# Moving rows of a three-layer float32 kernel at unlike byte places modulo 256

## The diff under test

A row of `acts0` becomes 568 floats (2272 bytes) in place of 576 (2304 bytes), a row of the rings 516 floats (2064 bytes) in place of 512 (2048 bytes). Each array still begins at the weights' place modulo 256, but its rows don't: the rows of `acts0` step by 224 bytes modulo 256 and those of the rings by 16.

```diff
-ROW0 = 576
+ROW0 = 568
+RING_ROW = HALF + 4
...
         half_at = [keep.at, keep.at + 4 * ((2 * DC - 1) * ROW0 + W)]
+        half_at[1] += (w_at - half_at[1]) % PHASE
...
-        h_hi = mlp.take("h_hi", [P, RING, HALF], F32R)
-        h_lo = mlp.take("h_lo", [P, RING, HALF], F32R)
+        h_hi = mlp.take("h_hi", [P, RING, RING_ROW], F32R)
+        mlp.at += (w_at - mlp.at) % PHASE
+        h_lo = mlp.take("h_lo", [P, RING, RING_ROW], F32R)
...
-                                                    act[:, (u.first + k) % RING, :], start=(k == 0 and i == 0),
+                                                    act[:, (u.first + k) % RING, 0:HALF], start=(k == 0 and i == 0),
...
-                nc.scalar.activation(h_hi[:, u.chunk % RING, :], u_act[:, s, :], ACT.Square)
+                nc.scalar.activation(h_hi[:, u.chunk % RING, 0:HALF], u_act[:, s, :], ACT.Square)
...
-                nc.vector.tensor_tensor(h_lo[:, r, :], u_act[:, u.chunk % 2, :], h_hi[:, r, :].bitcast(F32), ALU.subtract)\
+                nc.vector.tensor_tensor(h_lo[:, r, 0:HALF], u_act[:, u.chunk % 2, :], h_hi[:, r, 0:HALF].bitcast(F32), ALU.subtract)\
```

More of the change, by code:

```diff
@@ L307, in unit_pe @@
                             last = nc.tensor.matmul(ps[:, u.bank + c, :], w[:, k * 256 + c * P:k * 256 + (c + 1) * P],
-                                                    (h_lo if low else h_hi)[:, (u.first + k) % RING, :],
+                                                    (h_lo if low else h_hi)[:, (u.first + k) % RING, 0:HALF],
                                                     start=(k == 0 and i == 0), stop=(k == FG // P - 1 and i == 2))
```

## What the kernel has to compute

```python
h  = einsum('btd,de->bte', x, w_in)
...                                   # three different mixers
x  = norm(x + einsum('bte,ed->btd', mix, w_out))
ff = square(relu(einsum('btd,df->btf', x, w_up) + b))
x  = norm(x + einsum('btf,fd->btd', ff, w_down))
```

## The kernel as it stood

| | |
|---|---|
| median of three runs | 3663.24 us |
| profiled execution, its own time | 3661.55 us |
| its span | 3659.4 us |
| granted TensorE clock, mean | 0.995 of full |
| TensorE matmul busy | 3598.4 us, 98% |
| weight load busy (overlaps) | 2959.4 us, 81%; one takes 188 ns |
| VectorE busy | 2144.2 us, 59% |
| ScalarE busy | 1579.6 us, 43% |
| DMA | 93 GB/s mean |

### Profiler output for the unedited kernel

How to read it: one execution, slowest core, us unless ns; L and a number is a source line. 1 busy time by engine, 2 the same in 40 slices (tenths; PEclk the granted TensorE clock), 3 DMA queues, 4 the chain that set the end, 5 groups by cost and what they waited for, 6 DMA issues and landing times.

```text
span 3659.4 us, 50653 instructions
## 1 busy us (share of the span) xinstructions
PE 3598.4 (98%) x21121; PEld 2959.4 (81%) x21121; DVE 2144.2 (59%) x3262; ACT 1579.6 (43%) x2544; POOL 81.4 (2%) x85
## 2 busy tenths in 40 slices
PE   8999899999999999999999999999999999999998
PEld 5888778788888878888888889888888888888887
DVE  5741687775345578757588564366655266555333
ACT  5451666644334444535344452333443333434333
POOL 0000121000000000000000000000000000000000
PEclk9999899999999999999999999999999999999999
DMA  5124321324322222222222322222222222223222
GB/s 202 47 72 113 78 68 51 119 92 115 106 97 98 96 84 78 96 97 93 90 78 93 98 88 91 93 81 87 86 94 97 93 87 81 84 95 121 98 98 87
DMA packets 118891, 340.27 MB, mean 93 GB/s; under 512 B 20089, under 2 KB 32393, under 8 KB 118537
## 3 DMA queue, kind: packets, MB, share of 16 engines
q1 hardware_dynamic: 116424, 331.52, 28.0%
q0 software_dynamic: 2240, 5.51, 0.7%
HBM read 318.47 MB, written 20.06 MB: 93 GB/s over the span
## 4 chain that ended last, share of the span: by engine, by line
PE 94%; DVE 4%; ACT 1%; issue 1%; DMA 0%; SPq 0%; ACTq 0%; DVEq 0%
PE ps L341 54%; PE ps L319 28%; PE ps L1337 1%; PE ps L821 1%; PE ps L2847 1%; PE ps L1045 1%; PE ps L1693 1%; PE ps L1660 1%; DVE n_s L1782 1%; PE ps L1348 1%; PE ps L2276 0%; DVE g_D L1524 0%; PE ps L2303 0%; PE ps L1670 0%; PE ps L1380 0%
## 5 line engine op out<-in xcount | busy, mean ns | idle before, releaser
L341 PE MATMUL ps<-acts,w_hi 128*128 128x512 f32 (+1 forms) x6064 | 1813.1, 383 | 2.5 <-ACT l_vf L2683 0.8
L341 PEld LDWEIGHTS ps<-acts,w_hi 128*128 128x128 f32 x6064 | 1110.2, 188 | 231.9 <-issue 10.6
L341 PE MATMUL ps<-acts,w_lo 128*128 128x512 f32 (+1 forms) x3032 | 1136.1, 381 | 0.0
L280 DVE TENSOR_TENSOR w_lo<-w_raw,w_hi 128x1024 fp32r<-128x1024 f32 x539 | 657.8, 1221 | 390.9 <-ACT w_hi L275 387.9
L275 ACT ACTIVATE w_hi<-w_raw 128x1024 fp32r<-128x1024 f32 x539 | 563.6, 1050 | 500.3 <-DMA w_raw<-in_w_mlp 316.5
L341 PEld LDWEIGHTS ps<-acts,w_lo 128*128 128x128 f32 x3032 | 561.5, 188 | 110.0
L319 PE MATMUL ps<-h_hi,w_hi 128*128 128x512 f32 x1528 | 478.0, 394 | 0.0
L319 PE MATMUL ps<-h_lo,w_hi 128*128 128x512 f32 x1528 | 471.1, 390 | 0.0
L319 PE MATMUL ps<-h_hi,w_lo 128*128 128x512 f32 x1528 | 470.9, 389 | 0.0
L386 DVE TENSOR_TENSOR h_lo<-u_act,h_hi 128x512 fp32r<-128x512 f32 x192 | 132.8, 692 | 436.4 <-ACT u_act L376 435.9
L402 DVE TENSOR_TENSOR xT<-xT,ps 128x1024 f32<-128x1024 f32 x191 | 232.8, 1219 | 235.1 <-PE ps L319 234.4
(11 more groups left out here) (392 smaller groups left out, 2944.0 us busy)
## 6 DMA issues: line engine op xcount, KB each, us to landing
w_raw<-in_w_mlp SPq DMA_DIRECT2D x384, 512.0 KB, 3.4
w_raw<-in_w_in SPq DMA_DIRECT2D x107, 512.0 KB, 3.4
w_raw<-in_w_out SPq DMA_DIRECT2D x48, 512.0 KB, 3.4
n_bias<-na_tab SPq DMA_DIRECT2D x36, 256.0 KB, 4.6
xT<-in_x SPq DMA_DIRECT2D x8, 512.0 KB, 8.2
x<-xT SPq DMA_DIRECT2D x2, 2048.0 KB, 8.2
g_row<-gate_rows SPq DMA_DIRECT2D x16, 256.0 KB, 3.4
xT<-x SPq DMA_DIRECT2D x2, 2048.0 KB, 12.4
```

The costliest lines, as they stand in the source:

```text
L280: nc.vector.tensor_tensor(w_lo[u.z][:, :], w_raw[u.z][:, :], w_hi[u.z][:, :].bitcast(F32), ALU.subtract).then_inc(w_split[u.z], 1)
L341: last = nc.tensor.matmul(ps[:, bank, 0:t1 - t0], w[:, k * P:(k + 1) * P], acts(h, low, k, t0, t1), start=(i_k == 0 and i == 0), stop=(i_k ...
```

## Forecast, written ahead of the run

TensorE's matmul pitch was taken to bound the kernel; with no penalty for displaced rows and slack for writes, the likeliest sum was zero: 3662 us, no measurable change, range 3638 to 3688 us, chance within 0.2% 0.44.

## Timing with the edit

Slower: a run takes 1.2% more time than it did.

| | before | after |
|---|---|---|
| median | 3663.65 us (4 runs, 3659.82 to 3664.07) | 3707.99 us (4 runs, 3707.63 to 3709.98) |
| profiled execution, its own time | 3661.55 us | 3707.97 us |
| its span | 3659.4 us | 3705.9 us |
| granted clock, mean | 0.995 | 0.994 |

The change made the kernel slower: ratio 1.012, 95% interval 1.0106 to 1.0133, or 44 us; that is little, but well clear of the spread of the runs. The lines of code have moved by 3: L344 is the former L341, L322 the former L319.

What follows compares the result with a forecast made beforehand.

Steps and rivals of the forecast that it cites:

- What bounds: Whole kernel: TensorE bounds it, 94% of the last-ending chain matmuls, 82% on L341 and L319; matmul pitch counts.
- What is affected: About 3,660 matmuls of L341 and 3,670 of L319, some 7,300 together; one nanosecond on each is 7 us.
- displaced rows show no penalty: 264-column matmuls at other places modulo 256: 0.120 us against 0.110 for columns alone; so likeliest sum for displaced rows zero.
- The other side: Rows 16 or 32 bytes off a 64-byte boundary need another fetch, 3.3 ns more: 3687 us; slower by over 0.2%, 0.27.
- The possible gain: Smaller extra belongs to the place: 7,300 displaced matmuls x 3.3 ns, 24 us off, 3639 us; faster by over 0.2%, 0.29.

## Afterwards

### Why the prediction was wrong

**The main cause.** TensorE's pitch, the time from one matmul's start to the next, depends on the place of the moving row modulo 256 bytes against that of the weights. Where both are alike, a 512-column float32r matmul with its own weight load starts every 226.7 ns once the stream has settled; with all rows 32, 128 or 192 bytes from the weights' place it starts every 233.3 ns. With all rows moved by 32 bytes against the weights the kernel took 3742.6 us, against 3663.9 of the kernel before in the same series; with weights and rows moved together by the same 32 bytes it took 3665.0. The change displaced a part of the rows only, and took 3708.0 us.

**What bounds: right.** The prediction said that TensorE's pitch on the two code lines of the dense products sets the time. The distances between starts grew by 45.1 us over the trace and the median by 44 us; 43.5 us of the 45.1 are on those two lines. ScalarE's and VectorE's busy times stayed within 0.5 us, so writing displaced rows cost nothing, as was said.

**What is affected: nearly right.** It counted 7,300 matmuls, the ones whose row is displaced, and took the first half's to be one half of the 8,376 wide ones that read `acts0` or `acts1`; by the layout they are 4,008, which makes 7,160. In the trace the wide matmuls on `acts0` take 21 us more and those on the rings 20 us more, and the ones whose row lies at the weights' place share in it (231.0 ns in `acts0`). The kernel before shows why: after a pause at 796.0 us the distances of its like rows are 639, 233, 236, 224, 231, 236, 228, 232, 231 and only then 227, 227, 226. In the changed kernel, at the 22 points where a unit of the undisplaced second half follows straight on ring rows, the first eight distances average 227 to 232 ns each, and those from the ninth on 226.5 to 226.9. So the stream needs eight or nine matmuls to settle, and in the displaced arrays the place changes after three or six. The two nearly cancel in the sum, as the rows at the weights' place pay too, and the displaced ones pay less in a mixture of places than all at one place: the change cost 44 us / 7,160 = 6.2 ns for each displaced matmul, the kernel with all rows 32 bytes off 79 us / 12,960 = 6.1 ns.

**The step that failed: "displaced rows show no penalty", hence a sum of zero.** It was read from the 264-column matmuls of the kernel before, of which one start lies 192 and the other 224 bytes modulo 256 from the weights, and which have a smaller extra over their columns than the wide ones. Two things differed at once, width and place. The runs part them. With all rows moved by 32 bytes one of the two narrow starts falls on the weights' own place, and it takes 120.7 ns, no less than the 120.6 and 121.2 ns of the two unlike starts before; so the small extra belongs to the width, and it told nothing of the wide ones, which in the same kernel went from 227 to 233.3 ns. Nor are narrow ones free of the effect at every place: with all rows moved by 192 bytes they take 123.3 ns on the mean, against 120.9 before. The wide matmuls of the trace before all have the weights' place and one pitch of 227 ns: it held no evidence on a wide one at another place, and the term should have been left open, with a wider range, and not put at zero.

**The other side: right in direction, wrong in mechanism and size.** It was said that rows off a 64-byte boundary need one more fetch, 3.3 ns each, 3687 us. With the whole layout off that boundary nothing changed (3665.0 us), and with all rows on it but 192 from the weights the kernel took 3745.6 us. The cost is 6 ns, not 3.3, so the time ended outside of the range (3638 to 3688 us). That the slower side was named is no merit of its mechanism.

**The possible gain** of 24 us by a smaller extra has no run in its favour: no kernel with displaced rows was faster.

### What to carry to other kernels

In a stream of wide float32r matmuls that each load new weights, put the start of the moving rows and of the weights at the same place modulo 256 bytes: that was worth 2% here, where TensorE is the bound (3663.9 and 3663.3 us against 3739.0 to 3745.6), and costs a little padding. Modulo 128 is not enough (3739.0 us), and moving both together by 32 bytes changed nothing. When a trace holds only one value of what is to be changed, look for a comparison in which nothing else differs, or widen the range.

### What the runs showed of the hardware

That two reads of one engine are coupled was unexpected. With only their places against each other changed, a settled pitch went from 226.7 to 233.3 ns, at a granted clock of 1.00 in the windows of both kernels (full, 2.4 GHz); at that rate these are 544 and 560 cycles for 512 columns. The Trainium skill, "TensorE: Matmul & The Clock Gate", section "Step-by-step: what each phase is for", says that loading the next tile's weights "doesn't steal SBUF read bandwidth from the running matmul", as the two reads have ports of their own. The measurement differs: the matmuls start 3% further apart when the moving row's place is unlike that of the weights, and the measurement decides. By that rule all kernels here would have taken the same time.

The effect runs the other way round as well. One line of the first layer's mixer has the roles exchanged: its weights are slices of the activations, and its moving rows are the weight slots, which the change didn't displace. Where its weights come from `acts0`, the mean distance went from 227.1 to 232.1 ns; where they come from `acts1`, from 226.9 to 227.6 ns. The group after, both arrays together (391 ns mean before, 394 after):

```profile
L824 PE MATMUL ps<-w_hi,acts 128*128 128x512 f32 x128 | 40.1, 394 | 1.2 <-issue 1.2
```

Each unlike place has a steady pattern of its own, and the settled mean is the same: at 32 the distances repeat as 235, 233, 234, 231, at 192 as 231, 236, at 128 as 229, 238, 229, 237, all of them 233.3 ns. Not every unlike place need cost as much: on the line with exchanged roles, in the kernel with all rows moved by 192 bytes, the moving rows lie 64 modulo 256 from the weights, and its 192 matmuls start 229.1 ns apart. A kernel with all rows at 64 was not run. Rows in the kernel before lie at 0 and at 256 modulo 512 by turns with one pitch, so a period of 256 suffices. What it is in the reads that meets, a bank or a turn of arbitration, no run here shows.
